# Moving the query-side modulation sums from GpSimd and ScalarE to VectorE, and loading a kernel's opening in pieces

**Profile.** The page is one execution under the profiler, slowest core; times in us unless marked ns, Lnnn a source line. Parts: engine busy times, 40 slices in busy tenths (PEclk is TensorE's granted clock), DMA queues, the critical chain, the costliest instruction groups (busy, mean ns, idle before and its releaser), DMA issues.

```text
span 869.3 us, 14778 instructions; the slowest of 8 cores (860.5 to 869.3 us)
## 1 busy us (share of the span) xinstructions
PE 814.2 (94%) x6178; PEld 771.0 (89%) x6178; DVE 564.9 (65%) x768; ACT 432.0 (50%) x655; POOL 228.5 (26%) x148
## 2 busy tenths in 40 slices
PE   4899999999999887999998889999999989999997
PEld 3699999999999877999998889999999977999975
DVE  4645776554775957669999998668432236366776
ACT  4735454546856345456555555456343337223453
POOL 0000000000710432246889996112600000011100
PEclk9899999999999988999999999999999999999999
DMA  8723334334458656477888785558023129996841
GB/s 250 255 101 136 136 108 146 107 137 146 146 195 267 239 196 199 151 267 237 275 300 273 243 282 197 183 173 264 12 97 122 73 70 331 346 305 231 297 178 48
DMA packets 27539, 167.76 MB, mean 193 GB/s; under 512 B 3056, under 2 KB 3696, under 8 KB 11120
## 3 DMA queue, kind: packets, MB, share of 16 engines
q1 hardware_dynamic: 19872, 136.82, 44.6%
q10 hardware_dynamic: 7200, 26.32, 9.9%
q0 software_dynamic: 400, 3.67, 1.5%
HBM read 166.54 MB, written 0.26 MB: 192 GB/s over the span
## 4 chain that ended last, share of the span: by engine, by line
PE 58%; DVE 16%; ACT 9%; issue 7%; POOL 5%; DMA 4%; SPq 1%; ACTq 1%; DVEq 0%; POOLq 0%
PE ps L1470 13%; PE ps L1471 12%; PE ps L1472 12%; PE ps L1521 11%; DVE w_lo L987 8%; ACT w_hi L551 5%; DMA w_raw<-w 4%; DVE mod_junk L1177 2%; DVE ff L1267 2%; PE ps L1633 1%; PE ps L1656 1%; POOL a_lo L516 1%; POOL hm_lo L489 1%; DVE ft L1261 1%; POOL pw L500 1%
## 5 line engine op out<-in xcount | busy, mean ns | idle before, releaser
L987 DVE TENSOR_TENSOR w_lo<-w_raw,w_hi 128x2048 fp32r<-128x2048 f32 (+3 forms) x107 | 242.7, 2270 | 115.2 <-ACT w_hi L551 105.5
L551 ACT ACTIVATE w_hi<-w_raw 128x2048 fp32r<-128x2048 f32 (+1 forms) x93 | 175.8, 1890 | 84.4 <-PE ps L1472 70.0
L1470 PE MATMUL ps<-xf_hi,w_hi 128*128 128x256 f32 x352 | 100.9, 287 | 14.1 <-DVE ft L1261 13.4
L500 POOL TENSOR_TENSOR pw<-pw,cb 128x1024 f32<-128x1024 f32 x32 | 97.6, 3053 | 60.5 <-DMA pw<-w_mod 60.5
L1472 PE MATMUL ps<-xf_hi,w_lo 128*128 128x256 f32 x352 | 99.4, 282 | 0.0
L1471 PE MATMUL ps<-xf_lo,w_hi 128*128 128x256 f32 x352 | 98.9, 281 | 0.0
L1470 PEld LDWEIGHTS ps<-xf_hi,w_hi 128*128 128x128 f32 x352 | 66.2, 188 | 17.7 <-DVE w_lo L987 16.5
L1521 PE MATMUL ps<-hf,w_raw 128*128 128x98 f32 x704 | 79.2, 275 | 1.2 <-DMA w_raw<-w 1.2
L1521 PEld LDWEIGHTS ps<-hf,w_raw 128*128 128x128 f32 x704 | 78.8, 192 | 1.4 <-DMA w_raw<-w 1.4
L1470 PE MATMUL ps<-xg_hi,w_hi 128*128 128x256 f32 (+1 forms) x256 | 74.1, 289 | 0.0
L1471 PE MATMUL ps<-xg_lo,w_hi 128*128 128x256 f32 (+1 forms) x256 | 73.7, 288 | 0.0
(11 more groups left out here) (340 smaller groups left out, 2255.0 us busy)
## 6 DMA issues: line engine op xcount, KB each, us to landing
w_raw<-w SPq DMA_DIRECT2D x122, 1024.0 KB, 6.7
pw<-w_mod ACTq DMA_DIRECT2D x32, 512.0 KB, 4.8
wm<-w_mod ACTq DMA_DIRECT2D x16, 512.0 KB, 8.0
w_raw<-w SPq DMA_DIRECT2D x4, 768.0 KB, 4.7
xall<-xall SPq DMA_DIRECT2D x4, 512.0 KB, 12.5
tab<-rpb POOLq DMA_DIRECT2D x1, 1536.0 KB, 12.5
cst<-cst SPq DMA_DIRECT2D x1, 1186.0 KB, 16.5
x<-x SPq DMA_DIRECT2D x1, 1088.0 KB, 21.2
```

The source lines that it names most:

```text
L500: pool.tensor_tensor(pw[n % 2][:, :], pw[n % 2][:, :], cb[:, 0, :], ALU.mult).then_inc(pw_mul, 1)
L551: act.activation(whi[j % SPLIT_SLOTS][:, 0:cols], raw[SLOT[n]][:, 0:cols], ACT.Copy).then_inc(w_hi, 1)
L987: return v_.tensor_tensor(to, full, high.bitcast(F32), ALU.subtract)
L1470: mm(o, w_h, x_h, start=first, stop=False, **kw)
```

**Old kernel.**

- median of 3 runs: 870.88 us (867.2 to 937.53)
- profiled execution: 871.08 us, span of the slowest core 869.3 us
- busy: TensorE, VectorE, ScalarE, GpSimd: 94%, 65%, 50%, 26%
- first product of the kernel: at 10.54 us
- longest wait of TensorE after that, on memory attention's VectorE work: 6.0 us (L1721), 3.9 us (L1713)
- GpSimd multiplies L500: 32, 97.6 us busy
- one sum on VectorE, L1177: 1.21 us and 0.08 us to read the sum
- low part of a whole unit on VectorE, L987, between 540 and 600 us: 2.29 us
- bias table's load on GpSimd's queue, 1.5 MB: 12.5 us

**Reference program.**

```python
def adaln(cond, w_mod, b_mod):
    return jnp.split(jax.nn.silu(cond) @ w_mod + b_mod, N_MOD, axis=-1)
...
sh1, sc1, g1, sh2, sc2, g2 = adaln(c[:, None, :], p['w_mod'], p['b_mod'])
csh1, csc1, cg1, csh2, csc2, cg2 = adaln(c_ctx[None, None, :], p['w_mod'], p['b_mod'])
h = modulate(rms_norm_2(x, p['norm1']), sh1, sc1)
hc = modulate(rms_norm_2(xc, p['norm1']), csh1, csc1)
...
y = neighbourhood_attention(q, k, v, kc, vc, rpb) @ w_o
x = x + g1 * y
x = x + g2 * conv_ffn(modulate(rms_norm_2(x, p['norm2']), sh2, sc2), *p['ffn'])
```

**Patch.**

- The 32 query-side blocks are no longer multiplied on GpSimd and summed on ScalarE. Each is one VectorE multiply-and-sum: 11 in the `down` units, 21 between the steps of `na_k` and `na_q`. The first 11 are loaded by ScalarE's queue into the existing ring, the last 21 by GpSimd's queue into three buffers of their own, once the bias table is finished.
- Two of the earlier sums move from `up` to stand beside `mem_o`; the rest of `up` keeps one sum per unit while they last.
- The first weight unit comes in quarters, the second in halves ahead of the constants, and `xall` in eight parts through the queues of SyncE and ScalarE. Splitting follows the pieces. The statistics move from between units 0 and 1 into unit 1.
- Six products on a zeroed tile stand ahead of the first real one.
- Buffers and constants move in memory for this, the semaphores of the norms are shared by engine, and one load, that of `ndown` 8, moves behind all `nup` loads.

```diff
 MOD_STEPS = [(b, vec) for b in range(2 * KT) for vec in range(2)]
+MOD_FIRST = len(MOD_STEPS)
+DOWN_BLOCKS = 11
+MOD_STEPS += [(b, 0) for b in range(2 * KT, 2 * KT + DOWN_BLOCKS)]
+OWN_FROM = 2 * KT + DOWN_BLOCKS
 CTX_FROM = 10
-POOL_BLOCKS = MOD_BLOCKS - 2 * KT
-MOD_EARLY, OWN_EARLY = 10, 10
+OWN_BLOCKS = MOD_BLOCKS - OWN_FROM
+MOD_EARLY, OWN_RING = 12, 3
+LAST_STEP = [max(s for s, (block, _) in enumerate(MOD_STEPS) if block == b) for b in range(OWN_FROM)]
+OWN_STEPS = {("na_k", 0): (0, 0, 1), ("na_k", 1): (2, 0, 1), ("na_k", 2): (2, 0, 0), ("na_q", 0): (1, 0, 2), ("na_k", 3): (1, 0, 1),
+             ("na_q", 1): (2, 0, 3), ("na_q", 2): (0, 2, 2), ("na_q", 3): (0, 1, 0)}
...
-                sp.dma_start(x_to[:, j, :], x_parts[:, j, :]).then_inc(x_in[j], 16)
+            for j in range(4):
+                part = slice(QUARTER * j, QUARTER * j + QUARTER)
+                sp.dma_start(raw[0][:, part], t["w"][0][:, part]).then_inc(first_in[j], 16)
+                if j:
+                    sp.dma_start(x_to[:, j, SEQ:], x_parts[:, j, SEQ:]).then_inc(x_in[2 * j + 1], 16)
+            for h in range(2):
+                part = slice(HALF * h, HALF * h + HALF)
+                sp.dma_start(raw[1][:, part], t["w"][1][:, part]).then_inc(second_in if h == 0 else w_dma[1], 16)
             sp.dma_start(cst[:, :], t["cst"]).then_inc(cst_in, 16)
-            load(1)
+            load(2)
             sp.dma_start(x1[:, :, :].rearrange("p k n -> p (k n)"), t["x1"]).then_inc(x1_in, 16)
-            for u in LOADS[2:]:
+            for u in LOADS[3:]:
                 load(INDEX[u])
             for p in range(4):
...
                 add_square("q", k, acc_q[:, :], sq_x[:, k % 2, :])
-            def multiply_own(n):
-                pool.wait_ge(pw_in[n % 2], 16 * (n // 2 + 1))
-                pool.tensor_tensor(pw[n % 2][:, :], pw[n % 2][:, :], cb[:, 0, :], ALU.mult).then_inc(pw_mul, 1)
-            pool.wait_ge(silu_c, 1)
-            for n in range(OWN_EARLY):
-                multiply_own(n)
-                i = n - (OWN_EARLY - 3)
-                if i >= 0:
-                    for k in (2 * i, 2 * i + 1):
-                        add_square("f", k, acc_f[:, :], sq_x[:, k % 2, :])
-            for k in range(KT - 2, KT):
+            for k in range(KT):
                 add_square("f", k, acc_f[:, :], sq_x[:, k % 2, :])
             for i in range(FT):
-                multiply_own(OWN_EARLY + i)
                 pool.wait_ge(a_h, i + 1)
...
                 pool.tensor_tensor(tab[:, h, :], cst[0:T2, C_WIN:C_WIN + T1], tab[:, h, :], ALU.subtract).then_inc(tab_done, 1)
+            for m in range(OWN_BLOCKS):
+                if m == 1:
+                    pool.wait_ge(xr_done, KT)
+                if m >= OWN_RING:
+                    pool.wait_ge(own_done, m - OWN_RING + 1)
+                pool.dma_start(own_w[m % OWN_RING][:, :], t["w_mod"][OWN_FROM + m]).then_inc(own_in[m % OWN_RING], 16)
             for i in range(FT):
...
         @block.scalar
         def _(act):
+            x_parts = t["xall"].rearrange("p (k n) -> p k n", k=KT)
+            act.dma_start(xall[:, 0, :], x_parts[:, 0, :]).then_inc(x_in[0], 16)
             act.dma_start(vec[:, :], t["vec"]).then_inc(vec_in, 16)
+            for k in (1, 2, 4, 6):
...
+            def second_half(h):
+                part = slice(HALF * h, HALF * h + HALF)
+                act.wait_ge(second_in if h == 0 else w_dma[1], 16)
+                act.activation(whi[1][:, part], raw[1][:, part], ACT.Copy).then_inc(first_hi if h == 0 else w_hi, 1)
             for k in range(KT):
                 if k % 2 == 0:
-                    act.wait_ge(x_in[k // 2], 16)
+                    j = k // 2
+                    part = slice(QUARTER * j, QUARTER * j + QUARTER)
+                    act.wait_ge(first_in[j], 16)
+                    act.activation(whi[0][:, part], raw[0][:, part], ACT.Copy).then_inc(first_hi if j < 3 else w_hi, 1)
+                    if k == 0:
+                        act.wait_ge(vec_in, 16)
+                act.wait_ge(x_in[k], 16)
                 act.activation(xa_hi[:, k, :], xall[:, k, :], ACT.Copy, scale=vcol(V_MIX + k)).then_inc(xa_h, 1)
-                if k == 1:
-                    act.wait_ge(w_dma[0], 16)
-                    act.activation(whi[0][:, HALF:], raw[0][:, HALF:], ACT.Copy).then_inc(w_hi, 1)
+            second_half(0)
+            second_half(1)
             for k in range(KT):
                 square("all", k, sqt[:, k % 2, :], xall[:, k, :])
...
-                act.dma_start(pw[n % 2][:, :], t["w_mod"][2 * KT + n]).then_inc(pw_in[n % 2], 16)
-            def sum_own(n):
-                act.wait_ge(pw_mul, n + 1)
-                b = 2 * KT + n
-                act.activation(pw[n % 2][:, :], pw[n % 2][:, :], ACT.Copy, accum_out=mod_sum[:, b:b + 1]).then_inc(pw_sum, 1)
-                if n + 2 < POOL_BLOCKS:
-                    load_own(n + 2)
+            def load_after(s):
+                if s in LAST_STEP and LAST_STEP.index(s) + 2 < OWN_FROM:
+                    load_mod(LAST_STEP.index(s) + 2)
...
+            v_.memset(warm[:, :], 0.0).then_inc(warm_in, 1)
...
-            low(wlo[0][:, 0:HALF], raw[0][:, 0:HALF], whi[0][:, 0:HALF]).then_inc(first_lo, 1)
-            dve.wait_ge(vec_in, 16)
             for k in range(KT):
+                if k % 2 == 0:
+                    j = k // 2
+                    part = slice(QUARTER * j, QUARTER * j + QUARTER)
+                    dve.wait_ge(*((first_hi, j + 1) if j < 3 else (w_hi, 1)))
+                    low(wlo[0][:, part], raw[0][:, part], whi[0][:, part]).then_inc(first_lo if j < 3 else w_lo, 1)
+                    if k == 0:
+                        dve.wait_ge(vec_in, 16)
                 dve.wait_ge(xa_h, k + 1)
                 gained_low(xa_lo[:, k, :], xall[:, k, :], vcol(V_MIX + k), xa_hi[:, k, :]).then_inc(xa_l, 1)
-                if k == 1:
-                    dve.wait_ge(w_hi, 1)
-                    low(wlo[0][:, HALF:], raw[0][:, HALF:], whi[0][:, HALF:]).then_inc(w_lo, 1)
+            for h in range(2):
+                part = slice(HALF * h, HALF * h + HALF)
+                dve.wait_ge(*((first_hi, 4) if h == 0 else (w_hi, 2)))
+                low(wlo[1][:, part], raw[1][:, part], whi[1][:, part]).then_inc(first_lo if h == 0 else w_lo, 1)
             for k in range(KT):
...
                     dve.wait_ge(xf_h, k + 1)
                     gained_low(xf_lo[:, k, :], xT[:, k, :], vcol(V_FFN + k), xf_hi[:, k, :]).then_inc(xf_l, 1)
+                if 1 <= i < 3:
+                    mod_step()
...
                     x = xT[:, 2 * p:2 * p + 2, :]
                     v_.tensor_tensor(x, x, tiles("down", j, T1, 2), ALU.add).then_inc(x_new, 1)
+                mod_step()
                 split_next("down", j)
                 if j == 0:
...
+            own_at = [0]
+            def own_steps(count):
+                for _ in range(count):
+                    m = own_at[0]
+                    own_at[0] += 1
+                    if m == 0:
+                        dve.wait_ge(hq_done, KT)
+                    else:
+                        dve.wait_ge(own_done, m)
+                    dve.wait_ge(own_in[m % OWN_RING], 16 * (m // OWN_RING + 1))
+                    b = OWN_FROM + m
+                    v_.tensor_tensor_reduce(out=own_junk[:, :], in0=own_w[m % OWN_RING][:, :], in1=cb[0][:, :], scale=1.0, scalar=0.0,
+                                            op0=ALU.mult, op1=ALU.add, accum_out=mod_sum[:, b:b + 1]).then_inc(own_done, 1)
             for n, (name, i) in enumerate(HEAD_UNITS):
+                before_scale, before_split, after_split = OWN_STEPS.get((name, i), (0, 0, 0))
                 na_raw(name, i)
+                own_steps(before_scale)
                 if n:
                     na_scale(*HEAD_UNITS[n - 1])
+                own_steps(before_split)
                 split_next(name, i)
+                own_steps(after_split)
             na_scale(*HEAD_UNITS[-1])
+            dve.wait_ge(own_done, OWN_BLOCKS)
+            bias_mod(2 * KT, MOD_BLOCKS, 2 * KT).then_inc(mod_vec, 1)
+            dve.wait_ge(mod_vec, 7)
+            v_.scalar_tensor_tensor(gain2, modv[:, 4 * KT:5 * KT], 1.0, vec[:, V_N2:V_N2 + KT], ALU.add, ALU.mult).then_inc(mod_vec, 1)
+            dve.wait_ge(mod_vec, 8)
...
+            pe.wait_ge(warm_in, 1)
+            for _ in range(WARM):
+                mm(bank(7, 2 * P), warm[:, 0:P], warm[:, :], start=True, stop=True)
             def first_arrives(k):
                 pe.wait_ge(xa_l, k + 1)
-                if 256 * k == HALF:
-                    pe.wait_ge(w_lo, 1)
+                if k % 2 == 0 and k:
+                    pe.wait_ge(*((first_lo, k // 2 + 1) if k < 6 else (w_lo, 1)))
             s = slot("k", 0)
             feature_unit("k", 0, lambda k: xa_hi[:, k, :], lambda k: xa_lo[:, k, :], [bank(2 * s), bank(2 * s + 1)], arrive=first_arrives)
-            pe.wait_ge(cst_in, 16)
```

(94 more changed lines are left out.)

53 lines of the change are left out of this document (14 added, 39 removed).

**Outcome.** Change in run time: -4.3%.

The kernel went from a median of 869.94 us to 831.21 us, a ratio of 0.957 (95% interval 0.955 to 0.958): 38.7 us faster where 26 were forecast (the three undisturbed runs before took 867.2 to 870.9 us).

The account below looks back on a forecast made before the run. The prediction took TensorE to set the pace nearly everywhere and looked for where it idles or runs slow. Its sum was 871 - 10 (opening) - 16 (up) - 4 (memory attention) + 4 (costs) = 845 us, range 834 to 858.

Parts of the forecast that it names:

- `up`, forecast as 16 us: Feed-forward up stage: without GpSimd's multiplies a unit's VectorE work falls from 6.9 to about 5 us, below TensorE's 5.7; gain 16 us.
- The 18 us of slack: Feed-forward up stage, 400 to 520 us: 860 matmuls need 102 us at TensorE's undisturbed pace, so 18 are too many.
- Memory attention, forecast as 4 us: Memory attention: TensorE waits 6.0 and 3.9 us for VectorE, and ScalarE loses 32 sums; gain 4 us.
- The opening, forecast as 10 us: Kernel start: pieces on two queues start real products near 7 us, clock already raised, unit 1 in time; gain 10 us.
- three parts: Kernel start: first start 3 us, slow first products 2, later gap and low clock 6, less something for the transfers.
- the later gap: Kernel start, 24 to 36 us: TensorE busy 8.7 of 12 us, unit 1 queued behind constants; 6 us with the low clock.
- The costs, forecast as 4 us: VectorE's added sums, 11 in down, 21 in projections, two beside mem_o, stand ahead of evacuations and low parts; 4 us lost.
- the way to no gain: Neighbourhood projections: 21 late loads at 12.5 us each make the ring need 88 us instead of about 65, returning 23 us.

**Why the forecast fell short of the gain.**

**The main cause.** While one of GpSimd's 32 multiplies of 128 x 1024 ran, VectorE's low parts, sums and scalings were held up. With each of them cut to one column in the kernel before, all loads and all of ScalarE's sums left in place, the kernel took 835.0 us against 869.2, so this alone is 34 of the 38.7 us: `up` fell from 146.5 to 127.8 us, memory attention from 73.4 to 61.6, `down` from 67.3 to 63.8, the values of the changed kernel within 0.6. The main rival, that ScalarE's accumulating copies held up its list, fell: with them cut to one column the kernel took 867.7 us, and `up` did not move. Nor was it that ScalarE waited in order for GpSimd's products: these waits were 13.4 to 15.6 us by core before and 10.0 to 16.3 with the multiplies cut. Put back into the changed kernel as 32 lighter multiplies, of 1.9 to 2.5 us, they cost 13.9 us.

**`up`, forecast as 16 us: the mechanism right, the size 2.7 low.** The step read VectorE as full (117 of 120 us), its low part as 3.05 us beside the multiplies against 2.29 elsewhere, and TensorE's pace as the bound once it was relieved. All three were so: 2.29 us after, VectorE busy for 93.5 of 120 us, 996 matmuls where 860 had been. The 18 us of slack behind the 16 were counted over 120 of the stage's 146.5 us.

**Memory attention, forecast as 4 us: the term that was mis-sized; it measured 12.4 in the median and 17.7 on the slowest core.** The step priced this stage by the waits listed under TensorE, 6.0 and 3.9 us, and by ScalarE losing its 32 sums, and left out that the multiplies lengthen VectorE's instructions here too; it counted that in `up` only, where VectorE was full. There VectorE is not full, but it stands in a chain: scores, maximum, exponential, scaling, transpose, values. A low part of 3.84 us and a sum of 3.43 held the next scaling of the queries back by 3.8 us (7.7 us after the one before it, 3.9 in the changed kernel), and one pair of scalings of the exponentials took 4.84 us instead of 0.62. In one core, the low part (1.55 us over), four sums (3.44, 3.43, 3.38 and 3.17 instead of 1.22 us) and two pairs of scalings (2.52 and 4.84 instead of 0.62) are 16 us longer in sum than after. Not every one of them lies on the path, but the sum is of the size of that core's 17.7. With the multiplies cut to one column the stage took 61.6 us, so 11.8 of the 12.4 are theirs; some 2 us of that can be chance, as the stage took 71.3 us in a run that left its code alone. The waits listed under TensorE, 10.6 us, were only a part, since the products around them also ran at a lower clock. The two stretches of the kernel before with the longest waits, 300 to 320 and 340 to 360 us, both have a granted clock of 0.83; the first of them (busy time and count for TensorE, its weight loads, VectorE, ScalarE, GpSimd, then clock, DMA share, GB/s):

```profile
300.00:320.00 20.00, 14.88 (x84) 13.30 (x85) 14.97 (x17) 8.62 (x14) 7.34 (x2) 0.83 0.78 263
```

The Trainium skill, page "SBUF — State Buffer", section "Who interferes with whom", says that a VectorE instruction with two SBUF inputs contends with a GpSimd instruction that reads SBUF, that the shared ports are an exclusive lock, and that a VectorE instruction with at most one SBUF input, outside the two-port modes, does not contend. The traces agree: the low part, with two such inputs, begun at 289.92 us, ended at 293.76, 2.2 us after the multiply that ended at 291.61, and 2.2 us is about what it takes undisturbed (2.29); the instruction with one input from PSUM and one from SBUF (`ft`) took 0.68 us before and 0.69 after, with the multiplies and without. The pair of scalings reads one tile in SBUF and was held up as well, 4.84 us; whether it runs in a two-port mode no run here shows.

**The opening, forecast as 10 us: mis-sized, 5.7.** Two of its three parts failed. The first product was to start near 7 us instead of 10.5: on the slowest core it started at 11.7 (the 8 cores: 9.3 to 11.9 before, 9.5 to 11.7 after). ScalarE issues six transfers ahead of its table load, and they took it to 6.7 us; the vector of gains, second on its queue, landed at 10.0. ScalarE and TensorE of the kernel after, in order of time:

```profile
1.67 5.01 ACTq L561 DMA_DIRECT2D xall<-xall  x4
...
6.71 1.28 ACT L592 ACT_TABLE_LOAD   x1 [6.71 <-issue]
...
10.00 0.72 ACT L608 ACTIVATE xa_hi<-xall,vec 128x512 fp32r<-128x512 f32 x1 [1.27 <-DMA vec<-vec]
```

```profile
1.20 5.49 PE L1628 MATMUL ps<-warm 128*128 128x256 f32 x12 [1.20 <-DVE warm L1017]
11.73 0.77 PE L1510 MATMUL ps<-xa_hi,w_hi 128*128 128x512 f32 x1 [5.05 <-DVE xa_lo L1021]
```

and TensorE's stretches around them, in the columns named above:

```profile
8.00:10.00 2.00, 0.00 (x0) 0.00 (x0) 0.69 (x1) 0.63 (x2) 0.00 (x0) 1.00 1.04 346
12.00:17.00 5.00, 5.00 (x13) 3.84 (x13) 3.38 (x6) 3.34 (x7) 0.00 (x0) 0.50 1.03 241
```

The clock was to be raised already: it was, to 1.00 between 8 and 10 us, but the zeroed products end at 6.7 us, 5 us of waiting follow, and when the real ones came it was at 0.50. They ran at half pace (one per 0.43 us) until 17.4 us, 13 of them; in the kernel before it was 11. Without the zeroed products the time was the same, 830.5 to 831.4 us; with 17 instead of six the first real products ran at full pace and the opening still took 59.6 us: on most cores they began right behind the zeroed ones, at 11.1 us in the median instead of 10.3, and on the slowest core TensorE then waited 2.3 us for operands. The third part, the later gap, was right: between 24 and 36 us TensorE is busy for all 12 us. Weight unit 1 ahead of the constants, with its split and the statistics, put alone into the kernel before, shortened the opening by 5.1 us, so pieces, second queue and zeroed products together have 0.6 us left.

**The costs, forecast as 4 us for the sums in `down`, beside `mem_o` and in the projections: 4.3, all in the projections, by core 1.2 to 6.2.** `mem_o` stayed at 23.2 us. `down` got 11 sums and still became 3.5 us shorter, a gain that the forecast put at nothing: VectorE had room there, and the last two multiplies, begun at 525.8 and 532.3 us on the slowest core, where `down` begins at 526.0, no longer run beside it. With the multiplies cut to one column in the kernel before, `down` took the same 63.8 us. The forecast had named late loads as the way to no gain, 23 us; they came, in small. Two views of the waits of the kernel after in the projections, of all engines and of TensorE alone (waited for: us in total, times, longest):

```profile
DVE own_junk L1382 <- DMA own_w<-w_mod: 33.3, 7, 12.1
```

```profile
PE ps L1853 <- ACT k_sq L865: 2.2, 3, 1.4
PE ps L1510 <- DVE w_lo L994: 1.5, 1, 1.5
PE ps L1855 <- ACT q_sq L865: 1.0, 1, 1.0
```

VectorE waits 33 us for loads, 12 of them for the first, which GpSimd issues at 579.1 us, when the bias table is done. A load took 5.8 us in the median (3.6 to 12.2), not 12.5, and TensorE lost 4.7 us, of which 1.5 are for a low part that stands behind such sums. That these waits cause the 4.3 us is read from the trace; no run without them was made.

**Not in the forecast: 3.3 us in the last `up`.** The diff moves one load, `ndown` 8, behind all `nup` loads, and a late `nup` unit no longer keeps TensorE waiting (1.2 to 2.9 us before, by core; on the two cores with 2.9 us the granted clock was 0.96 in the mean of the stage, and on the two with the shortest waits 1.00). With only this and the opening's order moved, the last `up` took 78.8 us on all eight cores.

Together: 4.3 us too much for the opening and 0.3 too little cost, against 8.4, 2.7, 3.5 and 3.3 too little gain in memory attention, `up`, `down` and the last `up`: 13.3 of the 13.8 us between 845 and 831.2. So the total missed by less than its terms did, as the opening's miss took back about half of memory attention's.

**What to carry to other kernels.**

Before crediting GpSimd with free work, look at VectorE's durations for the same instruction with and without GpSimd beside it; here they differed by 0.8 to 4.2 us, and cutting 98 us of GpSimd's multiplies to one column was worth 34 us. Where such a stall falls into a chain of dependent steps, price it by the lengthened instructions themselves, one by one, since neither VectorE's busy share nor TensorE's listed waits shows it whole. In this opening the order of the transfers paid 5.1 us and all the rest 0.6. Early products on zeroes helped the pace of the real ones only where these followed at once, and there they delayed the first real one.

**What the hardware showed unexpectedly.**

- The multiply of 128 x 1024 on GpSimd took 1.9 us in memory attention when both inputs were the same tile and the output another, and 2.4 to 4.2 us with two tiles and the output in place of one of them. Which of the two differences counts was not tested.
- GpSimd's instructions are lengthened too: in the changed kernel its `a_lo` of 128 x 256 takes 2.54 us beside VectorE's 2.29 us low part, and with the multiplies cut to one column, in the kernel before, the shortest took 0.74. Those single columns took 1.0 us each in `up`, against 0.46 in memory attention. TensorE waited only 0.4 us for VectorE in `up` of the changed kernel, so there it costs next to nothing.
- Issuing transfers is not free on the engine that computes: four of them kept ScalarE for 5.0 us at the start of the changed kernel (4.2 to 4.9 in three other runs that have them).
